# A sigmoid gate projection rewritten from whole products into seven half-wide block products per pair of tiles

### Which function is being tuned?

```python
h = rmsnorm(x, norm1_g[l])                 # 512 x 1024
proj = h @ w_in[l]                         # its last 2048 columns are g_merge
...
gm = jax.nn.sigmoid(g_merge)
mix = gm[..., :D_MODEL] * (y_a @ w_a_out[l]) + gm[..., D_MODEL:] * (y_b @ w_b_out[l])
x = x + mix @ w_o[l]
```

### Which lines change?

Each group `g` of two neighbouring gate tiles (256 features) and two halves of tokens (256) and two halves of the contraction (512) is a 2x2 by 2x2 block product. It is now computed by seven products of four half-wide matmuls each, instead of eight such (which were two tiles of eight whole-width matmuls). Four sums of the normed input are made once and kept in ring place 4 to the end of the gates; four sums of the weights per pair are made by VectorE in place 5, two pairs deep. The weights' loads of the second block therefore use four places instead of six. Every product has its own evacuation: copies and sigmoids by ScalarE, additions from PSUM by VectorE. Some banks move (kc, vc, the transposes of q and k go to banks 4 and 5), and the sums for pairs 4 and 5 are made inside the attention loop.

```diff
@@ second_chunks (name of the chunk, last reader)
-    ... (("mg", 0), ("mg", 3, 0)), (("mg", 1), ("mg", 7, 0)),
-    ... (("mg", 2), ("mg", 3, 1)), (("mg", 3), ("mg", 7, 1)),
+    ... (("mg", 0), ("mh", 1, 3)), (("mg", 1), ("mh", 3, 3)),
+    ... (("mg", 2), ("mh", 5, 3)), (("mg", 3), ("mh", 7, 3)),
...
+GATE_PAIRS = KD // 2
+GATE_PRODUCTS = half_products(GATE_PAIRS)
+def last_gates():
+    out, m = [], 0
+    for i, (g, n) in enumerate(GATE_PRODUCTS):
+        out.append(("product", GATE_PAIRS + g, n))
+        if i in (10, 12, 16, 18, 23, 25):
+            out.append(("branch", m, None))
+            m += 1
+    return out + [("branch", i, None) for i in range(m, KD)]
...
+        two, high, main = (6, 2, 0) if g < GATE_PAIRS else (4, 0, 6)
+        fixed.update({("mh", g, n): {2: two, 3: high, 5: high}.get(n, main) + g % 2 for n in range(1, 8)})
+    fixed["kcT",] = 5
+    fixed.update({(x, t): 4 + t % 2 for x in ("qkT", "kkT") for t in range(NT)})
...
-            s = n % SLOTS
+            s = n % 4
...
@@ ScalarE
+            def gate_step(g, n):
+                key = ("mh", g, n)
+                half = bank[plan.bank(key)][:, 0:HALF]
+                low, high = slice(0, HALF), slice(HALF, T)
+                if n in (1, 6):
+                    take(key, gate_tile(g, 0)[:, low if n == 1 else high], ACT.Copy, half)
+                elif n == 7:
+                    take(key, gate_tile(g, 1)[:, high], ACT.Copy, half)
+                elif n == 4:
+                    take(key, gate_tile(g, 1)[:, low], ACT.Sigmoid, half)
+                elif n == 3:
+                    tile_evacuated(act, ("mh", g, 5))
+                    act.activation(gate_tile(g, 1)[:, high], gate_tile(g, 1)[:, high], ACT.Sigmoid)
+                    tile_evacuated(act, ("mh", g, 2))
+                    tile_evacuated(act, key)
+                    act.activation(gate_tile(g, 0), gate_tile(g, 0), ACT.Sigmoid).then_inc(gate_done, 1)
...
@@ VectorE
+            def sum_gate_w(g):
+                if g >= 2:
+                    dve.wait_ge(filled, plan.at["mh", g - 2, 3] + 1)
+                loaded2(dve, ("mg", g // 2))
+                dve.tensor_tensor(w_sum(g, 0), gate_w(g, 0, 1), gate_w(g, 1, 1), ALU.add).then_inc(sums_ready, 1)
...
+            def add_gate(g, n):
+                f, lo, kept = {2: (0, 0, 1), 5: (1, HALF, 7), 3: (0, HALF, 6)}[n]
+                key = ("mh", g, n)
+                dve.wait_ge(filled, plan.at[key] + 1)
+                tile_evacuated(dve, ("mh", g, kept))
+                x = gate_tile(g, f)[:, lo:lo + HALF]
+                dve.tensor_tensor(x, x, bank[plan.bank(key)][:, 0:HALF], ALU.add).then_inc(evac[plan.bank(key)], 1)
...
             norm_plain(2, "norm1_g_2")
+            sum_gate_h()
...
+                if t in (1, 2):
+                    sum_gate_w(t - 1)
...
+                if p in (20, 28):
+                    sum_gate_w(GATE_PAIRS + (p == 28))
...
@@ TensorE
-            def merge_gate(m, i):
...
-                fill(("mg", m, i), [(w[:, k, at:at + P], hT[:, k, :]) for k in range(KD)])
+            def gate_product(g, n):
+                key = ("mh", g, n)
+                b = plan.bank(key)
+                pe.wait_ge(evac[b], plan.turn(key))
+                left, right, summed = {
+                    1: (gate_w(g, 0, 0), h_part(0, 0), None), 2: (gate_w(g, 1, 0), h_part(1, 0), None),
+                    3: (w_sum(g, 3), h_part(1, 1), 4), 4: (gate_w(g, 1, 1), h_sum(3), 0),
+                    5: (w_sum(g, 0), h_sum(0), 1), 6: (w_sum(g, 1), h_sum(1), 3), 7: (w_sum(g, 2), h_sum(2), 2)}[n]
...
+                for k in range(4):
+                    ins = mm(bank[b][:, 0:HALF], left[:, k, :], right[:, k, :], start=(k == 0 and n in (1, 2, 5)), stop=(k == 3),
+                             skip_group_check=True)
+                ins.then_inc(filled, 1)
```

More of the change, by code:

```diff
@@ L174, in second_chunks @@
 def second_chunks():
-    out = [("q2", ("q2", 3)), ("kv2", ("kv2", 3)), ("kc", ("g2", 3)), ("ac", ("ac", 3)), (("mg", 0), ("mg", 3, 0)), (("mg", 1), ("mg", 7, 0)),
-           ("ax", ("ax", 3)), ("ab", ("ab", 3)), ("wa", ("mg", KD - 1, 2)), (("mg", 2), ("mg", 3, 1)), (("mg", 3), ("mg", 7, 1)),
+    out = [("q2", ("q2", 3)), ("kv2", ("kv2", 3)), ("kc", ("g2", 3)), ("ac", ("ac", 3)), (("mg", 0), ("mh", 1, 3)), (("mg", 1), ("mh", 3, 3)),
+           ("ax", ("ax", 3)), ("ab", ("ab", 3)), ("wa", ("mg", KD - 1, 2)), (("mg", 2), ("mh", 5, 3)), (("mg", 3), ("mh", 7, 3)),
            ("wb", ("mg", KD - 1, 3))]
@@ L195, in down_loads @@
     return [(("fo", q, i), before[q][i]) for q in range(KD // 2) for i in range(2)]
+GATE_PAIRS = KD // 2
+GATE_PRODUCTS = half_products(GATE_PAIRS)
+GATE_SUMS = 4 + 4 * 2 * GATE_PAIRS
+def last_gates():
[6 more added lines that the diff above has]
+    return out + [("branch", i, None) for i in range(m, KD)]
 HALF = T // 2
@@ L231, in program @@
     keys += [("q2", t) for t in range(NT)] + [("kv2", t) for t in range(NT)] + [("kc",), ("vc",)] + [("g2", t) for t in range(NT)]
-    keys += [("ac", 0), ("ac", 1)] + [("mg", m, 0) for m in range(4)] + [("kcT",)]
-    for j in range(2):
-        keys += [("mg", 4 + 2 * j, 0), ("mg", 5 + 2 * j, 0)] + [(n, t) for n in ("qkT", "kkT") for t in (2 * j, 2 * j + 1)]
+    keys += [("ac", 0), ("ac", 1)]
+    for i, (g, n) in enumerate(GATE_PRODUCTS):
+        keys += [("kcT",)] * (i == 14) + [(x, t) for x in ("qkT", "kkT") for t in (0, 1)] * (i == 21) + [("mh", g, n)]
+    keys += [(x, t) for x in ("qkT", "kkT") for t in (2, 3)]
     keys += [("cs", 0, 0), ("cs", 0, 1)]
@@ L238, in program @@
     keys += [("ax", 2)] + LOOP_FILLS
-    keys += [("ybT", t) for t in range(NT - 1)] + [("mg", 0, 1), ("ybT", NT - 1), ("mg", 1, 1)]
-    for m in range(KD):
-        keys += [("mg", m, 3)] + [("mg", m + 2, 1)] * (m + 2 < KD)
+    keys += [("ybT", t) for t in range(NT - 1)]
+    for i, (what, x, n) in enumerate(last_gates()):
+        keys += [("ybT", NT - 1)] * (i == 2) + [("mh", x, n) if what == "product" else ("mg", x, 3)]
     fixed = {key: 6 + i % 2 for i, key in enumerate([("ac", 2), ("ac", 3), ("ax", 0), ("ax", 1), ("ax", 2)] + LOOP_FILLS)}
     fixed.update({("ybT", t): 2 + t for t in range(NT)})
-    fixed.update({("mg", m, 1): 6 + m % 2 for m in range(KD)})
+    for g in range(2 * GATE_PAIRS):
+        two, high, main = (6, 2, 0) if g < GATE_PAIRS else (4, 0, 6)
+        fixed.update({("mh", g, n): {2: two, 3: high, 5: high}.get(n, main) + g % 2 for n in range(1, 8)})
+    fixed["kcT",] = 5
+    fixed.update({(x, t): 4 + t % 2 for x in ("qkT", "kkT") for t in range(NT)})
     fixed.update({("mg", m, 3): 2 + m % 2 for m in range(KD)})
@@ L350, in program @@
         hid_mm, hid_sb, kvc_mm = (sem(n) for n in ("hid_mm", "hid_sb", "kvc_mm"))
+        gate_done = sem("gate_done")
         mg_ready, conv_ready, silu_ready, out_sent = (sem(n) for n in ("mg_ready", "conv_ready", "silu_ready", "out_sent"))
@@ L485, in program @@
         mix2 = lambda m: A(20 + m)
-        gate2 = lambda m: A(16 + m % 4)
+        gate2 = lambda m: A(16 + m) if m < 4 else A(m)
+        gate_tile = lambda g, f: mix2(2 * g + f) if g < GATE_PAIRS else gate2(2 * (g - GATE_PAIRS) + f)
         actT = lambda m: A(m)
@@ L572, in w_part, with gate_w @@
             return slot2(("fi", m // 2), KD, 512)[:, 4 * k:4 * k + 4, at:at + P]
+        def gate_w(g, k, f):
+            at = (g % 2) * 256 + f * P
+            return slot2(("mg", g // 2), KD, 512)[:, 4 * k:4 * k + 4, at:at + P]
         def loaded2(eng, name):
@@ L616, in sums_down @@
         def sums_down(q, i):
-            return 4 * KF + (((1, 2, 3, 6), (4, 5, 7, 8))[q][i] if q < 2 else 4 * q + i + 1)
+            return GATE_SUMS + 4 * KF + (((1, 2, 3, 6), (4, 5, 7, 8))[q][i] if q < 2 else 4 * q + i + 1)
         EARLY = 6
@@ L1047, in _, with take_turned @@
                 act.activation(hid[:, g, 0:N_CMP], bank[4 + g][:, 0:N_CMP], ACT.Silu).then_inc(hid_sb, 1)
[L1048 to L1059, removed]
+            def gate_step(g, n):
[14 more added lines that the diff above has]
+                    act.activation(gate_tile(g, 0), gate_tile(g, 0), ACT.Sigmoid).then_inc(gate_done, 1)
+            def take_turned(j):
                 for t in (2 * j, 2 * j + 1):
@@ L1068, in _ @@
                                    bank[b][:, 0:256].rearrange("p (b n) -> p b n", b=2), ACT.Copy).then_inc(evac[b], 1)
+            for i, (g, n) in enumerate(GATE_PRODUCTS):
+                if i == 7:
+                    act.wait_ge(kc_sq, 1)
+                    act.activation(cstat[0:N_CMP, 0:2], cstat[0:N_CMP, 0:2], ACT.Sqrt, scale=1.0 / HD, bias=eps(0)[0:N_CMP]).then_inc(kc_rt, 1)
+                elif i == 14:
+                    b = plan.bank(("kcT",))
+                    act.wait_ge(filled, plan.at["kcT",] + 1)
+                    act.activation(KcT, bank[b][:, 0:N_CMP], ACT.Copy).then_inc(evac[b], 1)
+                elif i == 21:
+                    take_turned(0)
+                gate_step(g, n)
+            take_turned(1)
```

(106 more changed lines are left out.)

### Where does the old version spend its time?

How to read it: one execution, slowest core, us unless ns; L and a number is a source line. 1 busy time by engine, 2 the same in 40 slices (tenths; PEclk the granted TensorE clock), 3 DMA queues, 4 the chain that set the end, 5 groups by cost and what they waited for, 6 DMA issues and landing times.

```text
span 2633.5 us, 49158 instructions
## 1 busy us (share of the span) xinstructions
PE 2499.4 (95%) x20546; PEld 1391.9 (53%) x20546; DVE 1017.1 (39%) x2008; ACT 406.1 (15%) x797; POOL 204.4 (8%) x256
## 2 busy tenths in 40 slices
PE   5999989796999999999999999699999998999999
PEld 2444787653344433333344434345556544888888
DVE  5563655414333333333333333522145222455551
ACT  2411134412000000000000000101234201111100
POOL 0000000000111111111111111400000000000000
PEclk9999999897999999999999999799999999999999
DMA  7432000106999999999999998740200111132221
GB/s 278 152 128 96 3 2 1 67 1 252 414 421 421 421 421 421 421 421 421 421 421 421 420 421 326 250 163 33 96 33 33 32 32 64 64 96 65 88 66 54
DMA packets 143742, 550.46 MB, mean 209 GB/s; under 512 B 16920, under 2 KB 52836, under 8 KB 94240
## 3 DMA queue, kind: packets, MB, share of 16 engines
q1 hardware_dynamic: 127088, 515.22, 49.3%
q0 software_dynamic: 13984, 31.53, 3.4%
q10 hardware_dynamic: 2576, 2.36, 0.3%
HBM read 537.25 MB, written 16.78 MB: 210 GB/s over the span
## 4 chain that ended last, share of the span: by engine, by line
PE 91%; DVE 3%; ACT 2%; DMA 2%; issue 1%; POOL 1%; SPq 0%; POOLq 0%; DVEq 0%; ACTq 0%
PE psum L2502 25%; PE psum L2091 20%; PE psum L2518 13%; PE psum L2788 10%; PE psum L2817 5%; PE psum L2251 2%; PE psum L2423 2%; PE psum L2707 2%; PE psum L2684 1%; DMA ring<-in_ada_w 1%; PE psum L2365 1%; PE psum L2391 1%; PE psum L2662 1%; PE psum L2672 1%; PE psum L2378 1%
## 5 line engine op out<-in xcount | busy, mean ns | idle before, releaser
L2502 PE MATMUL psum<-ring,arena 128*32 128x512 f32 x6144 | 667.9, 594 | 9.7 <-DVE arena L1689 6.3
L2502 PEld LDWEIGHTS psum<-ring,arena 128*32 128x32 f32 x6144 | 196.7, 110 | 452.7 <-issue 452.1
L2091 PE MATMUL psum<-hT,ring 128*128 128x512 f32 x752 | 340.2, 609 | 3.3 <-ACT hT L834 3.3
L2518 PE MATMUL psum<-ring,arena 128*32 128x256 f32 x6144 | 338.3, 379 | 2.2 <-DVE arena L1723 2.1
L2518 PEld LDWEIGHTS psum<-ring,arena 128*32 128x32 f32 x6144 | 201.0, 110 | 146.7 <-issue 22.0
L2091 PEld LDWEIGHTS psum<-hT,ring 128*128 128x128 f32 x752 | 144.8, 196 | 181.7 <-issue 180.0
L1689 DVE STREAM_TRANSPOSE arena<-arena 128x768 f32<-128x768 f32 x33 | 32.3, 979 | 512.8 <-PE psum L2502 512.8
L764 POOL DMA_INDIRECT arena<-h_rows,small x102 | 108.0, 1059 | 1286.3 <-issue 679.1
L2788 PE MATMUL psum<-ring 128*128 128x256 f32 x704 | 159.1, 379 | 0.5 <-ACT arena L820 0.5
L1018 ACT ACTIVATE arena<-arena 128x768 f32<-128x768 f32 x32 | 27.0, 843 | 822.9 <-DVE arena L1709 822.9
L2788 PEld LDWEIGHTS psum<-ring 128*128 128x128 f32 x704 | 133.7, 190 | 19.1 <-ACT arena L820 0.9
(11 more groups left out here) (393 smaller groups left out, 2550.9 us busy)
## 6 DMA issues: line engine op xcount, KB each, us to landing
ring<-in_exp_w SPq DMA_DIRECT2D x384, 1024.0 KB, 12.7
ring<-in_w_in SPq DMA_DIRECT2D x15, 2048.0 KB, 8.0
ring<-in_ada_w SPq DMA_DIRECT2D x12, 2048.0 KB, 8.1
ring<-in_w_ffn_in SPq DMA_DIRECT2D x22, 1024.0 KB, 7.6
expert_rows<-arena POOLq DMA_DIRECT2D x128, 96.0 KB, 5.9
ring<-in_w_ffn_out SPq DMA_DIRECT2D x8, 1408.0 KB, 6.8
ring<-in_w_out SPq DMA_DIRECT2D x2, 2048.0 KB, 8.0
ring<-in_w_o SPq DMA_DIRECT2D x2, 2048.0 KB, 7.7
```

The lines of the kernel that those rows point to most:

```text
L2091: ins = mm(dst, l, r, start=(i == 0), stop=(i == len(parts) - 1))
L2502: ins = mm(bank[s][q * SG:(q + 1) * SG, :], XG[:, k, s * SG:(s + 1) * SG], w[:, q], start=(k == 0), stop=(k == KD - 1))
L2518: ins = mm(bank[3 + s // 2][q * SG:(q + 1) * SG, (s % 2) * 256:(s % 2 + 1) * 256], aT2k[:, s, k // 2, k % 2, :], w2_slot(k)[:, q * 256:(q ...
```

### What were the times without the change?

| | before |
|---|---|
| time, median of 3 runs | 2637.91 us (2633.4 to 2640.73) |
| the profiled execution, its own time | 2635.56 us |
| its span | 2633.5 us |
| TensorE matmul busy | 2499.4 us, 95% |
| VectorE busy | 1017.1 us, 39% |
| ScalarE busy | 406.1 us, 15% |
| chain that ended last | PE 91%, DVE 3%, ACT 2%, DMA 2% |

### What was expected?

The prediction took TensorE's matmuls to bound the gate stages: 13.6 us saved on streamed columns, less 2 us of small losses, left about 11.5 us gained, for 2626.5 us, range 2622 to 2634.

### Did it help?

The kernel needs nearly the same time, 0.4% less.

The median went from 2634.95 us (8 runs, 2632.8 to 2640.73) to 2624.22 us (8 runs, 2620.19 to 2631.53). That is 10.7 us less; the ratio is 0.996, with a 95% interval of 0.995 to 0.9971. The three runs behind the earlier median of 2637.91 us are the first three of the eight before. The profiled execution took 2620.38 us (span 2618.6 us), one of the quickest of its eight; before it was 2635.56 us (span 2633.5 us).

What follows compares the result with a forecast made beforehand.

Steps and rivals of the forecast that it cites:

- Columns: Gate stages: TensorE sets the time; 56 half-wide instructions replace 32 whole-width ones per pair, 13.6 us less over eight pairs.
- The sum behind the 13.6 us: Gate stages: a pair goes from 13.87 to 12.0 us, eight pairs from about 110 to 96.4 us.
- The cost of the scheme: Small losses at the transposes of q and k and in the attention loop, together 2 us.
- The transposes of q and k: First gate stage: sharing two banks, the last transposes wait for ScalarE's sigmoids of the last pair, some 1.5 us added.
- The weight sums inside the attention loop: Attention loop: four operations, about 2.8 us, fit idle time at pair 28 but less well at pair 20, 0.5 us.
- The end of the gates: End of the gates: it keeps its short wait for VectorE.
- VectorE and ScalarE beside TensorE: Gate stages: added sums, three additions and three copies per pair lie mostly beside TensorE, where both engines are nearly idle.
- The named way to be wrong: New gate stages: evacuations or late weights stall TensorE 2 us or more per pair, time 2642 us; chance of slower 0.05.
- The forecast of 11.5 us less: Whole kernel: 13.6 us saved in the gates less 2 us of small losses leaves about 11.5 us gained.

### Why was the prediction right, with some of its prices off?

**Columns: right, and the main cause.** The forecast was that the gates' matmuls (TensorE) set the time where the change acts, and that seven half-wide products stream 7/8 of the columns of a pair of whole tiles at the same rate per column, 13.6 us less over eight pairs. The first three pairs of gate tiles fell from 13.93 to 12.28 us each. With an eighth product put back into each pair and all else left as changed, the two gate stages grew by 13.82 us, to 3.44 us more than before the change, and the kernel took 2642.45 us against 2636.61 us before. So the two gate stages are shorter by the columns no longer streamed, 13.8 us, less 3.4 us that the scheme costs: 10.4 us of the 10.7 us by which the medians differ.

The sum behind the 13.6 us has two slips that nearly cancel. Eight old pairs were put at about 110 us, where 8 x 13.87 is 111.0, and a new pair at 12.0 us, where it measured 12.28. The rate per instruction leaves out about 0.2 us per pair that both forms pay: 12.28 us against 56 x 0.216 = 12.1.

The Trainium skill, in "TensorE: Matmul & The Clock Gate", section "Back-to-back issue gap", gives the spacing of isolated matmuls at full clock as a part that follows the columns and a small fixed one, N/2.4 + 2.5 ns for N columns. The trace agrees in the form: an instruction of 512 columns came every 0.429 us (16 in 6.87 us), one of 256 every 0.216 us (16 in 3.46 us), so that halving the width costs hardly anything. It differs in the size: by that figure 512 columns would take an estimated 0.216 us, and a float32 instruction of this kernel takes twice that, so the measurement decides.

**The cost of the scheme: 3.4 us in the gate stages, where 2 were forecast.** Its parts, from the traces:

- The transposes of q and k, which now share two banks, were priced at 1.5 us of waiting, for the last group alone. The last group took 2.70 us, from the last product before it to the next matmul, where it was 1.31 us: 1.39 us more, as forecast. The first group, priced at nothing, took 2.11 us where it was 1.31: 0.80 us more. With the transposes of k on banks of their own both went back to 1.31 us and the first gate stage took 52.82 us in place of 55.01. The mechanism, a bank that ScalarE has not emptied, was right; the term was too small, as only the second group had been counted.
- The last seven products of the first stage took 12.84 us, from 1845.72 to 1858.56, where the last pair took 13.87: 1.03 us less in place of 1.72. Of these 0.7 us, 0.47 are a wait of TensorE for ScalarE's copy. Product 4 goes into the bank of product 7, and no other product stands between them there, as one does in the other pairs. This was not forecast.
- The first three pairs gained 1.65 us each in place of 1.72, 0.2 us in all, and the second stage 6.59 us in place of 6.9, another 0.3 us. What these are was not looked for.
- The weight sums inside the attention loop were priced at 0.5 us. They cost nothing: from the loop's first scores to the second gates it is 118.24 us before (1953.81 to 2072.05) and 118.24 us after (1947.04 to 2065.28). Behind both sets of four sums VectorE still had to wait 0.44 and 0.45 us for TensorE. This step was wrong, on the safe side.
- The end of the gates kept its wait of two VectorE operations, as forecast.

The lines on these last two points, in the kernel after (VectorE's and TensorE's timeline; start us, length us, instruction; in brackets the idle time before it and what ended it):

```profile
1998.23 0.68 DVE L1326 TENSOR_TENSOR ring<-ring 128x512 f32<-128x512 f32 x1
1998.83 0.69 DVE L1327 TENSOR_TENSOR ring<-ring 128x512 f32<-128x512 f32 x1
1999.43 0.69 DVE L1329 TENSOR_TENSOR ring<-ring 128x512 f32<-128x512 f32 x1
2000.15 0.69 DVE L1331 TENSOR_TENSOR ring<-ring 128x512 f32<-128x512 f32 x1
2001.28 0.30 DVE L2020 TENSOR_TENSOR psum<-psum,cst 128x128 f32<-128x128 f32 x1 [0.44 <-PE psum L2774]
2143.31 20.84 PE L2193 MATMUL psum<-arena,ring 128*128 128x512 f32 x48 [1.78 <-DVE arena L2075]
```

**VectorE and ScalarE beside TensorE: right, but for the waits above.** VectorE's work in the first gate stage rose from 1.74 to 11.53 us of 55, and TensorE waited for none of its sums. The Trainium skill, in "VectorE: DVE Perf Modes", section "The TRN2 errata — SBUF-src ops pay a fixed extra latency per instruction", has 691 ns for a float32 tensor_tensor of 512 elements; the weight sums of that size took 0.68 to 0.69 us here.

**The named way to be wrong did not come.** It was stalls of 2 us or more per pair, from bank evacuations or from weights that come late through four ring places in place of six. No wait for a load shows in the gate stages. TensorE's waits in the first are 1.3 us and 0.5 us, over all four pairs, both for ScalarE; in the second its only one is for VectorE at the end, as long as before the change. The view of who waited for whom has (line that waited, line waited for; us in total, times, longest), first stage and then second:

```profile
PE psum L2181 <- ACT arena L1098: 1.3, 2, 0.9
PE psum L2692 <- ACT arena L847: 0.5, 1, 0.5
```
```profile
PE psum L2193 <- DVE arena L2075: 1.8, 1, 1.8
```

**What was luck.** The forecast of 11.5 us less and the measured 10.7 agree a little better than the gate stages alone (10.4 us) would. The projections ahead of the gates were 1.1 to 1.6 us shorter in both traces of the changed kernel (100.23 and 100.52 against 101.63 and 101.79 us), at a higher granted clock and with no idle time in the 20 us where it differs. That step was not in the forecast, and its cause stays open. The forecast time of 2626.5 us was reckoned from 2637.91 us, the median of three runs; over eight runs the kernel before took 2634.95 us, so that the changed kernel, at 2624.22 us, is 2.3 us below the forecast although the gain is smaller than forecast. The other 3 us of the 15 us between the first two traces are chance: the same changed kernel, traced again, had 4.9 us more in the attention and feed-forward parts together, and started its q projection 4.6 us later.

### What carries over to other kernels?

Where a float32 product is bound by TensorE and the other engines idle, seven block products in place of eight pay by the columns that they save, as long as the half-wide matmul keeps the rate per column, as it did here (13.8 us saved, 3.4 us of costs). Price the saving as an eighth of the time of these products, and then look for the places where fixed waits return. Those are small products set between the groups (transposes here), and the last group, which has no neighbour to hide an evacuation: give such transposes banks of their own (here 2.2 us of the stage), and check that no bank is written by two products in a row. When the expected gain is a few microseconds, compare the stages at fixed instructions in two traces of each kernel before explaining a difference of the spans.

### What did the runs show of the hardware?

The granted clock of TensorE fell inside busy work. It did so during the narrow matmuls of the gate projection (24 columns) and stayed down into the wide ones behind them, while TensorE never idled: over the same 20.2 us of the program its mean was 0.75 before the change and 0.83 after it. Its two levels are 1.2 and 2.4 GHz. Before the change it was at 0.50, the lower one, for the whole of these 5 us:

```profile
1785.80:1790.80 5.00, 5.00 (x7) 1.90 (x8) 4.76 (x15) 0.14 (x1) 0.00 (x0) 0.50 0.81 270
```

The same stretch after the change:

```profile
1786.00:1791.00 5.00, 5.00 (x9) 2.13 (x10) 4.79 (x12) 0.14 (x1) 0.00 (x0) 0.74 0.80 261
```

The 32 wide instructions behind the narrow ones began 16.9 and 16.6 us before the next group in the two traces of the kernel before, and 15.3 to 15.4 us in the four traces of kernels with the change.

After the compressed attention began, one and the same kernel had 0.97 in one execution and 0.90 in another over 50 us, and the whole stretch to the second gates differed by 3.3 us. The Trainium skill says in "TensorE: Matmul & The Clock Gate", section "What's actually happening", that the same kernel can show different numbers of slow matmuls from run to run; the two traces of the changed kernel agree for this stretch. For the stretch at 1786 us the lengths repeat with the kernel (projections of 101.79 and 101.63 us before, 100.23 to 100.82 us after), and there the measurement decides.
